# Hybrid decoder layer on one core: normalisation moved behind the product, gates' sums by scan instructions, and X^T by transposes

**Profile.** How to read it: one execution, slowest core, us unless ns; L and a number is a source line. 1 busy time by engine, 2 the same in 40 slices (tenths; PEclk the granted TensorE clock), 3 DMA queues, 4 the chain that set the end, 5 groups by cost and what they waited for, 6 DMA issues and landing times.

```text
span 2025.6 us, 39152 instructions
## 1 busy us (share of the span) xinstructions
PE 1952.9 (96%) x14427; PEld 1896.6 (94%) x14427; DVE 1209.8 (60%) x2417; ACT 936.3 (46%) x1846; POOL 200.2 (10%) x311
## 2 busy tenths in 40 slices
PE   6899999999999999999999999999999999999997
PEld 4789999999999999999989999999999999999996
DVE  3756656666664555546655566764466764466753
ACT  4434444454444444445554454443354443444533
POOL 4102111211110010110012100000000000000032
PEclk9999999999999999999999999999999999999999
DMA  7444545455445756655557566666556666566551
GB/s 164 115 114 133 148 128 149 133 133 140 136 131 153 186 151 169 170 144 160 178 148 198 136 161 164 166 166 166 166 156 162 161 160 168 167 166 167 155 146 64
DMA packets 566395, 307.87 MB, mean 152 GB/s; under 512 B 6379, under 2 KB 561475, under 8 KB 565971
## 3 DMA queue, kind: packets, MB, share of 16 engines
q1 hardware_dynamic: 523691, 278.22, 51.0%
q10 hardware_dynamic: 42400, 27.88, 4.8%
q0 software_dynamic: 192, 0.26, 0.2%
HBM read 293.32 MB, written 13.02 MB: 151 GB/s over the span
## 4 chain that ended last, share of the span: by engine, by line
PE 79%; DVE 7%; ACT 5%; issue 5%; POOL 2%; DMA 1%; ACTq 1%; DVEq 0%; POOLq 0%; SPq 0%
PE products L1689 23%; PE products L1691 22%; PE products L1690 22%; DVE w_lo L521 2%; ACT w_hi L514 2%; PE mixer L1669 2%; PE products L1669 1%; POOL sig L629 1%; PE mixer L1770 1%; PE mixer L1776 1%; PE mixer L1777 1%; PE mixer L1885 1%; DVE conv_out L1347 1%; DVE u_gate L1604 1%; DVE u_val L1604 1%
## 5 line engine op out<-in xcount | busy, mean ns | idle before, releaser
L521 DVE TENSOR_TENSOR w_lo<-w_raw,w_hi 128x512 fp32r<-128x512 f32 x1037 | 722.6, 710 | 706.5 <-ACT w_hi L514 703.8
L514 ACT ACTIVATE w_hi<-w_raw 128x512 fp32r<-128x512 f32 x1037 | 632.4, 627 | 664.9 <-PE products L1691 632.1
L1689 PE MATMUL products<-h_hi,w_hi 128*128 128x288 f32 x1536 | 481.1, 313 | 7.4 <-DVE w_lo L521 5.4
L1691 PE MATMUL products<-h_hi,w_lo 128*128 128x288 f32 x1536 | 458.1, 298 | 0.0
L1690 PE MATMUL products<-h_lo,w_hi 128*128 128x288 f32 x1536 | 457.9, 298 | 0.0
L1689 PE MATMUL products<-f_hi,w_hi 128*128 128x288 f32 x1408 | 418.4, 297 | 1.0 <-ACT r L1106 1.0
L1691 PE MATMUL products<-f_hi,w_lo 128*128 128x288 f32 x1408 | 418.0, 297 | 0.0
L1690 PE MATMUL products<-f_lo,w_hi 128*128 128x288 f32 x1408 | 414.7, 295 | 0.0
L1689 PEld LDWEIGHTS products<-h_hi,w_hi 128*128 128x128 f32 x1536 | 293.1, 191 | 22.8 <-DVE w_lo L521 11.3
L1690 PEld LDWEIGHTS products<-h_lo,w_hi 128*128 128x128 f32 x1536 | 293.0, 191 | 0.5
L1691 PEld LDWEIGHTS products<-h_hi,w_lo 128*128 128x128 f32 x1536 | 291.5, 190 | 0.0
(11 more groups left out here) (431 smaller groups left out, 2348.4 us busy)
## 6 DMA issues: line engine op xcount, KB each, us to landing
w_raw<-in_w_in SPq DMA_DIRECT2D x96, 1024.0 KB, 6.0
w_raw<-in_w_up SPq DMA_DIRECT2D x88, 1024.0 KB, 5.9
w_raw<-in_w_down SPq DMA_DIRECT2D x32, 1024.0 KB, 5.9
w_raw<-in_w_out SPq DMA_DIRECT2D x16, 1024.0 KB, 7.8
w_raw<-in_w_down SPq DMA_DIRECT2D x16, 768.0 KB, 4.9
w_raw<-in_w_branch_a SPq DMA_DIRECT2D x8, 1024.0 KB, 5.4
w_raw<-in_w_branch_b SPq DMA_DIRECT2D x8, 1024.0 KB, 5.3
S_sample<-in_state_gdn_S ACTq DMA_DIRECT2D x8, 512.0 KB, 4.2
```

What stands on the lines that cost most here:

```text
L514: nc.scalar.activation(ring_slot(whi, whi2, n, ring), raw[:, s % slots, 4 * j:4 * j + 4], ACT.Copy).then_inc(hi_ready, 1)
L521: nc.vector.tensor_tensor(ring_slot(wlo, wlo2, n, ring), raw[:, s % slots, 4 * j:4 * j + 4], ring_slot(whi, whi2, n, ring).bitcast(F32), A ...
L1689: mm(out, w_hi, x_hi, start=start, stop=False)
L1691: return mm(out, w_lo, x_hi, start=False, stop=stop)
```

**Starting point.**

| what | value |
|---|---|
| time, median of 3 runs (lowest to highest) | 2030.31 us (2029.37 to 2030.98) |
| the profiled execution's own time | 2027.79 us |
| its span | 2025.6 us |
| TensorE busy | 1952.9 us (96%) |
| VectorE busy | 1209.8 us (60%) |
| ScalarE busy | 936.3 us (46%) |
| GpSimd busy | 200.2 us (10%) |
| HBM traffic | 306 MB, 151 GB/s over the span |

**Reference program.**

```python
def _rmsnorm(x, w):
    y = x * lax.rsqrt(jnp.mean(x * x, axis=-1, keepdims=True) + EPS)
    return y * w

h = _rmsnorm(x, norm_mix_w)
proj = h @ w_in
g_qkv, g_z, g_a, g_b, m_qkv, m_i, m_f, m_o, gate_a, gate_b = jnp.split(proj, idx, axis=-1)
c = silu(causal_dwconv(g_qkv, gdn_conv_buf, gdn_conv_w))
g = -exp(A_log) * softplus(g_a + dt_bias);  beta = sigmoid(g_b)
G = jnp.cumsum(g, axis=-1)                   # within chunks of 64 tokens
ut = eye + where(strict, beta * (k @ k.T) * exp(G_i - G_j), 0)
u = triangular_solve(ut, v * beta);  w = triangular_solve(ut, k * beta * exp(G))
ig = m_i + ml_b_i;  lf = log_sigmoid(m_f + ml_b_f)
b = jnp.cumsum(lf, axis=-1)
d_max = max over s <= t of (b_t - b_s + ig_s)
# ... gated DeltaNet scan, mLSTM, branch products, merge, w_out, gated ConvFFN, final norm
```

**Modification.** x is loaded in four pieces of 512 columns, each followed by a quarter of the first weight unit. The raw x is turned; the rows' 1/rms (`r_tok`, from sums of squares spread to all partitions by a matmul) multiplies the products at their evacuation, which moves from ScalarE to VectorE. Fourteen matmuls on constants run first. The turns of x and the small constants go into the first slots. The small rows (two gates, two mLSTM gates) go through one bias, one softplus of 128 partitions; running sums and the running maximum, by doubling before, are one scan instruction each, with restarts set by a row of factors. In the inversion, X^T is no longer computed by matmuls beside X, but X is turned and copied by ScalarE.

```diff
+WARM = 14
-PREP_AT = [16 + 28 * h for h in range(8)]
+PREP_AT = [17 + 28 * h for h in range(8)]
 # SyncE
-            sp.dma_start(x_rows[:, 0:2], xp_rows).then_inc(x_in, 16)
-            sp.dma_start(x_rows[0:TS, 2], xs_rows).then_inc(x_in, 16)
+            for g in range(4):
+                cc = slice(g * NG, (g + 1) * NG)
+                sp.dma_start(x_rows[0:TS, 2, cc], xs_rows[:, cc]).then_inc(x_in[g], 16)
+                sp.dma_start(xs4[:, g], xs_rows[:, cc].rearrange("t (m p) -> m t p", p=P)).then_inc(x_in[g], 16)
+                sp.dma_start(x_rows[:, 0:2, cc], xp_rows[:, :, cc]).then_inc(x_in[g], 16)
+                sp.dma_start(raw[:, 0, 4 * g:4 * g + 4], w_in[:, 4 * g:4 * g + 4, 0:P]).then_inc(first_in[g] if g < 3 else landed[0], 16)
+            unit(w_in, 0, KT, columns("g", 0, 1), 0, 1, first=True)
...
+            sp.dma_start(sm_raw[:, :, 0:2 * H], w_in[:, :, c_ga:c_ga + 2 * H]).then_inc(small_in, 16)
 # ScalarE
-                nc.scalar.activation(squares[:, c % 2 * D:(c % 2 + 1) * D], x_rows[0:n, c], ACT.Square,
-                                     accum_out=rstd[0:n, c:c + 1]).then_inc(*st_a.done(name))
...
+                for g in range(4):
+                    yield 3 + g
...
+                    nc.scalar.activation(squares[0][:], x_rows[:, 0, g * NG:(g + 1) * NG], ACT.Square,
+                                         accum_out=ss_part[:, 0, g:g + 1]).then_inc(*st_a.done(f"sq{g}"))
...
+                    if l > 1:
+                        nc.scalar.activation(xx[:, 1, 0:TP], pm[:, 1, 0:TP], ACT.Copy).then_inc(*prep_a.done(f"xt{l - 1}"))
                     nc.scalar.activation(psb[:, 0:TP], pm[:, 2, 0:TP], ACT.Copy).then_inc(*prep_a.done(f"psb{l}"))
...
             def weights(slot):
                 split_hi(0, slot + 3, 4)
-                if slot and slot % 4 == 0:
-                    evacuate(slot // 4 - 1)
 # VectorE
-                nc.vector.tensor_scalar(x_rows[:, c], x_rows[:, c], rstd[:, c:c + 1], None, ALU.mult).then_inc(*st_d.done(f"xs{c}"))
...
-                for k in DOUBLE:
-                    yield 5 + k
-                    a_, b_ = cum[k % 2][:], cum[(k + 1) % 2][:]
-                    doubling("s", k, chunked2(a_), chunked2(b_), seqd2(a_), seqd2(b_), ALU.add)
+                g("G", scan_rows(G, anew[:, 0], steps_g[:], 0.0, ALU.mult, ALU.add))
...
+                g("b", scan_rows(b_row[:], anew[:, 1], steps_f[:], 0.0, ALU.mult, ALU.add))
...
+                g("mm1", scan_rows(mmx[:], anew[:, 2], c_row[:], 0.0, ALU.add, ALU.max))
...
+            def evacuate(t):
...
+                    tt(to[:, GPAD:GPAD + TP], src[:, 0:TP], r_tok[:, 0:TP], ALU.mult)
...
+                tt(to, src, r_tok[:], ALU.mult).then_inc(bank_free, 1)
+            def weights(slot):
+                split_lo(0, slot + 3, 4)
+                if slot == 12:
+                    evacuate(0)
+                    evacuate(1)
+                if slot >= 12 and slot % 4 == 0:
+                    evacuate(slot // 4 - 1)
...
-                    d(f"xx{l}", tt(xx[:, :, 0:TP], xx[:, :, 0:TP], pm[:, 0:2, 0:TP], ALU.subtract))
+                    d(f"xx{l}", tt(xx[:, 0, 0:TP], xx[:, 0, 0:TP], pm[:, 0, 0:TP], ALU.subtract))
 # TensorE
+            for _ in range(WARM):
+                mm(ps[:, 3, 0:P], ones[:], ident[:], start=True, stop=True)
...
+                for b in range(3):
+                    yield b
+                    for f in range(4 * b + 4 if b else 0, 4 * b + 8):
+                        turn_x(f)
...
+                    if l > 1:
+                        x_turned(PARTS if l == 2 else PARTS[:2])
...
-                        mm(pm[0:n, 0, cc], xx[0:n, 1, cc], psb[0:n, cc], start=True, stop=True)
-                        last = mm(pm[0:n, 1, cc], psb[0:n, cc], xx[0:n, 1, cc], start=True, stop=True)
+                        last = mm(pm[0:n, 0, cc], xx[0:n, 1, cc], psb[0:n, cc], start=True, stop=True)
```

More of the change, by code:

```diff
@@ L20 @@
 SLOTS = 16 * len(ORDER)
-PREP_AT = [16 + 28 * h for h in range(8)]
-SCAN_AT = [44 + 28 * h for h in range(8)]
+WARM = 14
+PREP_AT = [17 + 28 * h for h in range(8)]
+SCAN_AT = [45 + 28 * h for h in range(8)]
 MLSTM_AT = [274 + 14 * h for h in range(8)]
@@ L207, in build @@
         s0 = Region(b_scr, n_scr)
-        sm_raw = nc.alloc_sbuf_tensor_at("small_w", [P, KT, P], F32, offset=b_zm + size_of([P, 3, D]))
+        sx0 = Region(b_zm + size_of([P, 3, D]), 8 * TB)
+        sm_raw = sx0.put("small_w", [P, KT, 4 * H])
+        xs4 = sx0.put("x_s_rows_4", [P, 4, P])
+        squares = [sx0.put(f"squares{i}", [P, NG]) for i in range(2)]
+        ss_part, ss_pair, ss_sum = sx0.put("ss_part", [P, 3, 4]), sx0.put("ss_pair", [P, 3, 2]), sx0.put("ss_sum", [P, 3])
+        diag = s0.put("diag_of_sums", [P, 3, P])
         sm_hi, sm_lo = s0.put("small_w_hi", [P, KT, P], F32R), s0.put("small_w_lo", [P, KT, P], F32R)
@@ L222, in build @@
         e4, sw4 = s1c.put("e_sample_4", [H, P]), s1c.put("sw_sample_4", [H, P])
-        cum = [s1c.put(f"cum{i}", [H, 2, T]) for i in range(2)]
-        cmx = [s1c.put(f"cum_max{i}", [H, T]) for i in range(2)]
+        sm_row, lin, spl = (s1c.put(n, [P, T]) for n in ("small_rows", "linear_rows", "softplus_rows"))
+        s1c.at = s1c.end - size_of([H, 3, T])
+        anew = s1c.put("anew", [H, 3, T])
         sx, sy = Region(b_gq, n_gq), Region(b_scr, n_scr)
@@ L304, in build @@
         blocks, bank_free = sem("blocks_multiplied"), sem("bank_free")
-        x_in, rows_in, small_in, hcol_in = sem("x_rows_in"), sem("const_rows_in"), sem("small_w_in"), sem("head_cols_in")
+        x_in = [sem(f"x_rows_in_{g}") for g in range(4)]
+        first_in = [sem(f"first_block_landed_{g}") for g in range(3)]
+        norm_in, rows_in, small_in, hcol_in = (sem(n) for n in ("norm_rows_in", "const_rows_in", "small_w_in", "head_cols_in"))
         consts = sem("constants_made")
@@ L334, in build @@
         gate_a = Steps(sem("gates_act"), "expA abs exp ln beta eG er4 er wi emt fw sw")
[L335 to L340, removed]
+        gate_d = Steps(sem("gates_dve"), "smr lin mi sp g G gl1 gl2 colsA colsB colsE nbA nbB lf b c mm1 mm2 bl1 bl2 ml1 ml2 "
+                       + "mnew negmx wi1 emt fw sw1 sw2 ksc4 ksc colsC colsD colsF")
         gate_t = Steps(sem("gates_pe"), "cols cols2")
@@ new lines, in _ @@
+            old = a["state_gdn_conv"][0].rearrange("b j (g u p) -> (b j) g u p", u=4, p=P)
+            for u in range(4):
+                sp.dma_start(conv_rows[u * OLD:(u + 1) * OLD], old[:, :, u]).then_inc(rows_in, 16)
+            sp.dma_start(wgn[:], a["gdn_norm_w"].rearrange("a p -> p a")).then_inc(rows_in, 16)
+            sp.dma_start(sm_raw[:, :, 0:2 * H], w_in[:, :, c_ga:c_ga + 2 * H]).then_inc(small_in, 16)
+            sp.dma_start(sm_raw[:, :, 2 * H:], w_in[:, :, c_mi:c_mi + 2 * H]).then_inc(small_in, 16)
@@ L602, in _ @@
                     keep(part, [[L, n]], n * L * r + L - 1, -1)
+            done(pool.memset(hcol[:], 0.0))
+            for r, sign in ((0, 1.0), (32, -1.0), (64, 1.0), (96, -1.0)):
+                done(pool.memset(hcol[r:r + 32, 1:2], sign))
+            for n, rest, first in ((0, 1.0, 0.0), (1, 1.0, 0.0), (2, 0.0, NEG)):
+                done(pool.memset(anew[:, n], rest))
+                done(pool.memset(anew[:, n, TP:T].rearrange("h (b t) -> h b t", t=L)[:, :, 0:1], first))
+            done(pool.memset(anew[:, 0, CH:CH + 1], 0.0))
             assert made[0] == N_CONST
@@ L650, in prepare @@
                     put_old(h + 1)
-                yield 17
-                pool.wait_ge(*prep_d.after("xx1s", h))
+                yield 19
+                pool.wait_ge(*prep_a.after("xt1s", h))
                 if h >= 2:
@@ L700, in mlstm @@
                                    ALU.mult).then_inc(*mp.done("cs"))
-            pool.wait_ge(*st_d.after("old2"))
+            pool.wait_ge(*st_d.after("old1"))
             put_old(0)
@@ L777, in _ @@
[L777 to L783, removed]
@@ L792, in _ @@
                 act.wait_ge(*st_t.after(f"x{f}"))
-                nc.scalar.activation(h_hi[:, f], ps[:, f % 4, 0:T], ACT.Copy, scale=wn[:, 0, f:f + 1])\
+                nc.scalar.activation(h_hi[:, f], pm[:, f % 4, 0:T], ACT.Copy, scale=wn[:, 0, f:f + 1])\
                     .then_inc(*st_a.done(f"hi{f}"))
-            for b in range(3):
-                act.wait_ge(landed[0], 16)
-                nc.scalar.activation(whi[:, b], raw[:, 0, 4 * b:4 * b + 4], ACT.Copy).then_inc(hi_ready, 1)
+                if f % 4 == 3 and f < 15:
+                    act.wait_ge(first_in[f // 4], 16)
+                    nc.scalar.activation(whi[:, f // 4], raw[:, 0, f - 3:f + 1], ACT.Copy).then_inc(hi_ready, 1)
@@ L802, in gates_rows @@
             def gates_rows():
[L803 to L806, removed]
+                for g in range(4):
+                    yield 3 + g
+                    act.wait_ge(x_in[g], 48)
+                    if g:
+                        act.wait_ge(*st_a.after(f"sx{g - 1}"))
```

(154 more changed lines are left out.)

246 lines of the change are left out of this document (96 added, 150 removed).

**Estimate beforehand.** TensorE was taken as the bound, kept waiting by other engines where the change acts. From 2030 us, 23 + 11 - 6 = 28 us saved gave near 2000, taken as 1999 us for small loads leaving the start; range 1982 to 2014.

**After the run.** Run time went down by 1.6%.

| what | before | after |
|---|---|---|
| time, median of four runs | 2030.64 us | 1997.78 us (1996.07 to 1999.38) |
| ratio, 95% interval | | 0.9841 (0.9825 to 0.9856) |
| span of the profiled execution | 2025.6 us | 1995.6 us |
| TensorE busy | 1952.9 us | 1945.9 us |
| VectorE busy | 1209.8 us | 1218.3 us |

What follows compares the result with a forecast made beforehand.

Steps and rivals of the forecast that it cites:

- 6 for what moves behind it: Behind the earlier start: 3 us charged for late splits and 3 us for squares and small-weight splits between the first slots.
- 3 more for small loads: At the start: small loads also leave it, given only as the reason to take 1999 us instead of near 2000.
- The first product near 13 us: Start: first quarter of x lands by about 5 us, eight blocks turn in about 7 us; first product before at 36.30 us.
- About 23 us saved, all on the path that sets the end: Start: the first product moves from 36.30 to near 13 us, and all of about 23 us reaches the end.
- the charge of 3 us for squares and small weights: First slots: 3 us of remaining waits for squares and small-weight splits squeezed between them.
- late splits: Waits that remain for weight splits finishing late: 3 us charged against the savings.
- 11 of the 16 us lost around the first head, by scans: First head's preparation, 80 to 120 us: scans and one softplus replace VectorE's doubling sums, 11 of 16 us back.
- "TensorE gains nothing": Inversion: turning X for its transpose replaces as many matmuls, so TensorE gains nothing.
- The other side: VectorE in order: 96 evacuations each delay a split and TensorE waits, 38 us lost, about 2035 us; chance of slower 0.06.

**Why the time was right and two terms of the sum were not.**

The prediction was 1999 us, 31 us saved: 23 for the earlier start less 6 for what moves behind it, 11 for the gates' sums by scans, and 3 more for small loads, without a row for them (the sum alone gives 2002). The measured time was 1997.78 us. The total agrees by luck, because errors cancelled: the start with its charges brought 6 to 8 us less than 17, and two parts that had been priced at nothing brought 11. Built up step by step, the change consists of the parts below. Each step was timed against the kernel before, and placed by a mark: the start of an instruction that every kernel runs at the same place of its order, here the first exponent of the mLSTM heads, at 674.6 us before and 645.0 after.

| step | by the marks | by the ratio of times |
|---|---|---|
| running sums and maximum by scans | 8.9 us | 11 us |
| heads' steps one slot later | 6.0 us | 6 us |
| earlier start (x in pieces, matmuls on constants, scale on the products), softplus at once, evacuations on VectorE | 9.5 us | 11 us |
| X^T by turning | 5.2 us | 5 us |
| sum | 29.6 us | 32 us |

(The right column is the difference of the ratios 1, 0.9945, 0.9916, 0.9864 and 0.9841, times 2030 us; each ratio is uncertain by about 0.0015, 3 us, and a difference of two by some 4 us.) So the cause of the 32.9 us is not one part: the scans and the earlier start with what came along carry about a third each, the slot and the turned X the last third. The parts within the third step were not timed apart.

- **The first product near 13 us: right in time.** It started at 12.40 us instead of 36.30, but two errors cancel in it. The first quarter of x was to land by about 5 us; the turns began at 8.05, behind the 14 matmuls on constants. And the eight blocks took 4.4 us instead of about 7, as the clock stood at 1.00; with TensorE waiting for the whole of x first, the same turns ran at 0.50 and took 6.9 us.
- **"About 23 us saved, all on the path that sets the end": this step failed.** The third step alone lies between the kernel before with scans and shifted slots and the changed kernel with X^T by matmuls. It is 24.8 us ahead at the first product (12.8 against 37.6 us), 16.3 at slot 16, 13.6 at slot 32, 10.6 at slot 96 and 9.5 at the mLSTM. A slot is twelve products; the numbers count them from the first. Up to slot 16, 8.5 us are lost, and the trace shows to what: work that had stood ahead of the first product moved behind it. Between the first slots TensorE turns the other eight blocks (2 x 2.2 us) and the small constants (1.3), spreads the sums of squares (1.5) and waits for the last two (1.8 and 0.8): 9.8 us, of which the charge of 3 us for squares and small weights held a third. TensorE also waits 2.7 us for the gates' rows, a wait that the scans had removed in the old start. From slot 16 to slot 32 another 2.7 us go, and these go with the clock: TensorE's idle time is the same (5.6 and 5.4 us; 3.9 us for the first head's squares replace 3.2 us for a weight split and others), but the clock was 0.87 instead of 0.96, some 3.8 us of full speed by estimate. Another 4.3 us go between slot 32 and the last head, where the evacuations on VectorE are what differs; 3 us had been charged for late splits. There 1.8 us of the 4.3 are longer idle time of TensorE (5.8 against 4.0); what makes up the rest was not separated.
- **A start that is later does reach the end.** With TensorE waiting for the whole of x the first product came 12.5 us later and the mLSTM 9.7 us later, and the ratio to the kernel before rose from 0.984 to 0.990. That is as much as the whole third step brought, so in this order of loads the gain hangs on the pieces. (The last piece, queued behind three quarters of the first weights, came at 18.0 us; x whole and first in the queue landed at 10.45 us in the kernel before. Turning a raw x loaded that way was not tried.)
- **11 of the 16 us lost around the first head, by scans: right in size.** The scans alone, put into the kernel before, brought 8.9 us by the marks and 11 by the time, where the prediction had meant them and the single softplus together. Over 11 us of doubling steps on VectorE became 2.2 us there. About half of the gain is shorter waits (13.4 to 8.8 us), the rest, by estimate, the clock: it had been low behind the longest of these waits, and from slot 16 to slot 32 it was 0.96 instead of 0.85. With the earlier start part of this is given back: the stretch took 46.8 us before, 41.1 with the scans alone and 42.4 in the changed kernel, at a clock of 0.84. There the maximum rows stand ahead of the first head's product; moved five and six slots later they gave up to 3 us more by the marks, part of it by the clock.
- **"TensorE gains nothing" from X^T by turning: wrong.** The count of operations was right, their price was not. A 128 x 128 f32 matmul takes 0.22 us here and a turn 0.11; with X^T put back to matmuls the kernel took 2002.57 us and TensorE was busy 5.9 us longer from slot 32 to the last head. The chain of the kernel before showed it too: there each such matmul is a pair of instructions of 0.22 us. The Trainium skill's Perfetto Trace Analysis ("Transposes") asks that a logical transpose use the transpose and not a standard matmul, since it skips the arithmetic; the trace agrees as to the price, 0.11 against 0.22 us.
- **One slot later: not in the sum.** It was shown in the diff and priced at nothing. It is worth 6 us in the old kernel with scans and 6.2 us in the changed one (2006.22 us with the old slots). The waits that went were those for the squares and for v_new, the value rows that ScalarE copies in a head's scan: 4.5 us in the old kernel with scans. That they came from steps meeting the evacuations, which fall on every fourth slot, is argued and not shown.
- **The other side** (every evacuation delaying a split by its length, 38 us) did not come: from slot 32 to the last head, with the evacuations on VectorE at 447 ns each, the net loss of the third step was 4.3 us.

**What to carry to other kernels.**

Time won ahead of the first useful instruction counts only as far as the removed work is gone; what moves behind it is paid for there, on the same engine, so add up the moved instructions and waits before crediting the earlier start. A wait can cost twice, once by itself and once by the clock behind it, so read the clock in the stretch before putting a gain down to instructions saved. When lanes of work run at fixed slots, price the phase too: one slot against a periodic load was worth 6 us here, as much as the turned X. And compare kernels by marks in a common order: the same instruction's start in two traces tells where time is won and where it is given back, once the clocks of the two have been compared.

**What the runs showed of the hardware.**

- In the inversion a turn of a 128 x 128 f32 tile took one instruction of 0.11 us, start to start, a matmul of the same size two, 0.22 us. The three turns of a block of raw x (two of 128 rows, one of 32) took 0.53 us at a clock of 1.00 and 0.86 at 0.50.
- A scan over 288 columns on 8 partitions took 736 to 747 ns. The one for the maximum took 1351 to 1366 ns in three profiles in which a GpSimd multiplication began within 0.1 us of it; whether that is the cause was not tested.
- In the changed kernel TensorE went on at the low of its two clocks (1.2 GHz, 0.50 in the rows) after waits of 2.7 and 3.9 us (0.73 from 60 to 70 us, 0.83 from 80 to 100); after one of 10.4 us the clock was 0.50 from 10 to 30 us, though 28 instructions on constants had run just before. Not every such wait did it: after 2.5 us in the kernel before and 2.7 us in the one that waits for the whole of x, the clock was 1.00 from 70 to 80 us. The Trainium skill's TensorE: Matmul & The Clock Gate ("What's actually happening") says that activity releases the clock and idleness lowers it; the rows with a low clock agree. In the changed kernel the same instructions were followed by turns at once, and the clock stayed at 1.00 through the first products; in the profiles of the kernels with the old slots and with the later maximum rows, which start alike, x was waited for 1.2 and 0.4 us, and from 10 to 15 us the clock was 0.70 and 0.77. It cost nothing: slot 16 came at 58.6 and 58.7 us, against 58.6, as the waits behind it (1.8 us for the small constants) shrank to 0.2 and 0.7.
- A row's clock early in a profile can mislead: in the kernel before it reads 1.00 from 35 to 40 us, while the products of 288 columns started 0.24 us apart, as they did at 0.50 with the whole of x waited for; from 40.5 us on they started 0.13 us apart.
